# Prompt attention on one core: the value products of the selected and local branches as two 64-query halves on the column halves of the TensorE array

## The edit

Each value product of the selected and local branches is written as two products, of queries 0 to 63 and 64 to 127. Each takes 64 columns of `pT` as its stationary operand and writes to the 64 PSUM partitions of its queries. The moving operand (64 columns of `v_nat`) is the same for both. A no-op stands between the waits and the first of the products. The compressed branch is left as it was.

```diff
                 if br == CMP:
                     ins = pe.matmul(o_ps[:, g, br, :], pT[u % 2][0:NC_P, 0, :], vc_p[:, own(g)], start=True, stop=True)
                 else:
+                    pe.nop(nofuse=True)
                     for m, t in enumerate(tiles):
-                        ins = pe.matmul(o_ps[:, g, br, :], pT[u % 2][:, m, :], v_nat[:, t, br, own(g)],
-                                        start=(m == 0), stop=(m == len(tiles) - 1))
+                        for rows in (own(0), own(1)):
+                            ins = pe.matmul(o_ps[rows, g, br, :], pT[u % 2][:, m, rows], v_nat[:, t, br, own(g)],
+                                            start=(m == 0), stop=(m == len(tiles) - 1))
                 ins.then_inc(pv_done, 1)
```

## The computation

```python
s = jnp.einsum('bchgd,bchkrd->bchgkr', qc, kg) * SCALE          # selected branch
prob = _masked_softmax(s..., mask...)
return jnp.einsum('bchgkr,bchkrd->bchgd', prob.astype(vg.dtype), vg)
...
s = jnp.einsum('bnqhgd,bnkhd->bnqhgk', qg, kband) * SCALE       # local window
prob = _masked_softmax(s, mask[None, :, :, None, None, :])
o = jnp.einsum('bnqhgk,bnkhd->bnqhgd', prob.astype(vband.dtype), vband)
...
o = g[..., 0:1] * o_cmp + g[..., 1:2] * o_slc + g[..., 2:3] * o_win
```

## Where the time went without the edit

| | |
|---|---|
| median of 3 runs | 2678.54 us (2676.04 to 2688.17) |
| the profiled execution's own time | 2676.09 us |
| its span | 2673.5 us |
| TensorE matmuls, whole span | 2387.7 us busy (89%) |
| VectorE, whole span | 1159.6 us busy (43%) |
| value products of the change (L2227) | 1056 records, 148.0 us busy |
| prompt attention | from about 995 to 1340 us of the span |

### Profiler output for the unedited kernel

How to read it: one execution, slowest core, us unless ns; L and a number is a source line. 1 busy time by engine, 2 the same in 40 slices (tenths; PEclk the granted TensorE clock), 3 DMA queues, 4 the chain that set the end, 5 groups by cost and what they waited for, 6 DMA issues and landing times. The chain is left out here.

```text
span 2673.5 us, 44380 instructions
## 1 busy us (share of the span) xinstructions
PE 2387.7 (89%) x17738; PEld 2036.8 (76%) x17738; DVE 1159.6 (43%) x2119; ACT 787.5 (29%) x1505; POOL 212.6 (8%) x285
## 2 busy tenths in 40 slices
PE   4994975999977769999969999897999998999998
PEld 2552765999964458888838888643999998999998
DVE  1552783455534457777722111122222122555554
ACT  1121133344423334545420101011211112444442
POOL 0000231111011223110000000010000000000000
PEclk9997976999958978999979999998999999999999
DMA  5004211333224530000020111221211112112122
GB/s 193 28 0 148 48 29 68 114 138 128 80 115 186 226 117 1 1 1 1 1 63 24 48 47 24 79 79 59 73 39 47 43 43 90 41 48 74 42 79 75
DMA packets 133725, 183.22 MB, mean 69 GB/s; under 512 B 21952, under 2 KB 111745, under 8 KB 125089
## 3 DMA queue, kind: packets, MB, share of 16 engines
q1 hardware_dynamic: 114624, 91.09, 11.9%
q0 software_dynamic: 13664, 85.46, 8.4%
q10 hardware_dynamic: 5312, 4.96, 0.5%
HBM read 162.46 MB, written 23.16 MB: 69 GB/s over the span
## 5 line engine op out<-in xcount | busy, mean ns | idle before, releaser
L2941 DVE TENSOR_TENSOR f_a_lo<-aT,f_a_hi 128x1088 fp32r<-128x1088 f32 x128 | 164.2, 1290 | 100.4 <-ACT f_a_hi L2903 99.2
L1288 PE MATMUL c_h_ps<-c_xT_hi,c_w_hi 64*128 64x256 f32 (+1 forms) x1152 | 199.1, 312 | 0.9 <-ACT c_xb L1415 0.6
L1288 PE MATMUL c_h_ps<-c_xT_lo,c_w_hi 64*128 64x256 f32 (+1 forms) x1152 | 187.6, 292 | 0.0
L1288 PE MATMUL c_h_ps<-c_xT_hi,c_w_lo 64*128 64x256 f32 (+1 forms) x1152 | 187.5, 292 | 0.0
L2874 PE MATMUL f_ps<-f_a_hi,f_w_hi 128*128 128x384 f32 (+1 forms) x768 | 171.9, 332 | 11.0 <-DVE f_a_lo L2941 11.0
L2718 PE MATMUL e_ps<-e_h_hi,e_w_hi 128*128 128x384 f32 (+1 forms) x768 | 170.0, 329 | 11.6 <-DVE e_h_lo L2765 11.6
L2903 ACT ACTIVATE f_a_hi<-aT 128x1088 fp32r<-128x1088 f32 x128 | 141.8, 1112 | 120.3 <-PE f_ps L2874 120.1
L2874 PE MATMUL f_ps<-f_a_lo,f_w_hi 128*128 128x384 f32 (+1 forms) x768 | 170.1, 329 | 0.0
L2874 PE MATMUL f_ps<-f_a_hi,f_w_lo 128*128 128x384 f32 (+1 forms) x768 | 170.1, 329 | 0.0
L2718 PE MATMUL e_ps<-e_h_hi,e_w_lo 128*128 128x384 f32 (+1 forms) x768 | 169.7, 329 | 0.0
L2718 PE MATMUL e_ps<-e_h_lo,e_w_hi 128*128 128x384 f32 (+1 forms) x768 | 169.7, 329 | 0.0
(11 more groups left out here) (469 smaller groups left out, 4860.4 us busy)
## 6 DMA issues: line engine op xcount, KB each, us to landing
aT<-in_w_ffn SPq DMA_DIRECT2D x32, 512.0 KB, 4.0
f_w<-in_w_ffn SPq DMA_DIRECT2D x32, 512.0 KB, 3.5
m_w_g<-in_w_in SPq DMA_DIRECT2D x16, 512.0 KB, 5.2
w_qkv<-in_w_in SPq DMA_DIRECT2D x8, 652.0 KB, 19.8
scratch_x<-o_x POOLq DMA_DIRECT2D x9, 512.0 KB, 4.9
hT<-scratch_x POOLq DMA_DIRECT2D x4, 1152.0 KB, 7.1
scratch_hT_kept<-hT SPq DMA_DIRECT2D x1, 4352.0 KB, 19.5
hT<-scratch_hT_kept SPq DMA_DIRECT2D x1, 4352.0 KB, 14.9
```

What stands on the lines that cost most here:

```text
L1288: ins = pe.matmul(h_ps[:, h, 0:n], w1_parts[wp][rows, v, 2 * c + l + CS * half, :], xT[c % RING][xp][rows, l * n + half:l * n + half + n], ...
L2941: dve.tensor_tensor(a_lo[n % AB][:], aT[:, KC * c + k, :], a_hi[n % AB][:].bitcast(F32), ALU.subtract).then_inc(a_split, 1)
```

## Forecast, written ahead of the run

TensorE was taken to bound the prompt attention; 58 us less work, with about 20 us given back and a little for 128 no-ops, made the stage 38 us shorter: 2640 us, range 2620 to 2668 us.

## Measured

Change in run time: -0.54%.

The kernel with the halves takes 2669.68 us (median of 14 runs, 2658.98 to 2674.53), against 2679.72 us for the kernel before (14 runs beside them). The ratio is 0.9946, with a 95% interval of 0.9928 to 0.9964: about 10 us or half a per cent faster, where 38 us were forecast.

The account below looks back on a forecast made before the run.

Parts of the forecast that it names:

- Two halves side by side: Value products: two half products together need about 0.11 us per key tile, where the full-width product needs 0.22 us.
- The fear that the halves would run one behind the other: Value products: halves in sequence make 0.30 us per key tile, 42 us more, about 2720 us; chance of slower 0.06.
- The size of the work removed: TensorE's value products: 528 x 0.11 = 58 us of work lost, all in the order that bounds the stage.
- What gives it back: Attention stage: about 20 of 58 us returned, as VectorE must be busy for 264 us and its operations wait.
- TensorE as the bound: Prompt attention: TensorE bounds it, busy for 75 of 80 us in middle stretches and 322 of the stage's 345 us.

## Afterwards

### Why the prediction was wrong

The forecast was 38 us faster; measured were about 10 us (ratio 0.9946). The main cause, in two parts: the halves take only about 25 us out of TensorE's order instead of 58 (an estimate from the step times below), since each branch of each query tile pays for going into the divided array and out of it again; and of those 25 us some 15 are swallowed, because the chain of scores, mask, maximum, exponential and copy through VectorE and ScalarE, called the ring here, takes nearly as long as TensorE's order did. A query tile is 128 queries and has four branches with these products (selected and local, two groups); a key tile is 128 keys, with one product. Query tiles are counted from 0 within a head.

- **Two halves side by side: right.** The prediction said that two half products would need about 0.11 us for a key tile where the full-width product needs 0.22. Measured: 0.031 us from record to record, four records to a key tile, 0.124 us. The fear that the halves would run one behind the other did not come true. The Trainium skill's TensorEngine Tiling (Array Packing), Theoretical Speedup, gives up to a factor of 2 for a dimension of at most 64; the trace has 0.224 to 0.124 us, a factor of 1.8.

- **The size of the work removed: the step that failed.** The sum was 528 products of 0.11 us, 58 us, with nothing for the seams, that is for going into the divided array and out of it. The seams have a price. The step from a score record to the first product went from a median of 0.112 to 0.207 us, and the step from the last product to a transpose from 0.112 to 0.153 by the median. For a branch of n key tiles, full width takes (2n - 1) x 0.112 us from its first record to its last and the halves (4n - 1) x 0.031; with the steps in and out the saving is 0.10n - 0.22 us. Of the 0.22 us, 0.14 are the longer steps in and out; the other 0.08 are there because the last record of a branch is followed by the step out and not by a faster record. Over 528 products in 128 such branches the formula gives 53 - 28 = 25 us, which even with nothing given back would have made about 2655 us and not 2640. With the masks left out and the maximum taken over 64 columns alone, TensorE was busy for all of a long query tile in both forms. There, query tiles of 20, 22 and 24 products were 1.08, 1.25 and 1.45 us shorter with the halves; the formula gives 1.1, 1.3 and 1.5, and 0.10 us for each product alone would have made 2.0, 2.2 and 2.4. The whole kernels were 25 us apart in that form (2628.72 and 2653.84, one run each), but that this equals the estimate is partly luck, as the attention makes only 17 us of it in the traces. Short branches gain least: by this formula one of two key tiles gains nothing. The no-op is not the cause: without it the step in stayed at 0.207 us, and the time at 2669.05 us.

- **What lies at the seam.** The traces show the time of the step, not what the array does in it. The Trainium skill, TensorEngine Tiling (Array Packing), Key Properties, says that "Changing tiling mode (not just tile) drains the TensorE". The trace agrees as to where the cost sits: 0.207 instead of 0.112 us into the column halves.

- **What gives it back: the right mechanism, mis-sized.** The prediction gave back 20 of 58 us to VectorE and to the waits between engines, from VectorE's sum of 264 busy us in a stage that would have been 287, and let 38 us through; of the 25 us really taken out about 10 came through. A sum of busy times is a floor for an engine whose queue never waits, and this one does. VectorE can take a maximum only when scores are there, ScalarE exponentiates after that and copies transposes in the same queue, and TensorE cannot transpose into a buffer that has not been copied out. In query tile 6 of the first head, seven products took 0.68 us less and the wait behind them was 0.65 us longer; from VectorE's maximum through exponential and copy to the transpose behind that wait it was 2.82 us before and 2.81 after. Tiles 4 to 6 lost only 0.26 to 0.38 us each, and stood at 11.28, 12.01 and 12.74 us. At full width, with 400 of the 528 products left out altogether, these tiles still took 10.88 us (tile 4; 11.55 before) and 12.15 us (tile 6; 13.11 before) where the clock was full, with TensorE busy for three quarters of them. With VectorE's mask additions left out, which takes no work from TensorE, full width took 2672.13 us and the halves 2639.91: their distance went from 10 to about 30 us (in tiles 4 to 7, at full clock, from 8.7 to 16 us), and on tile 5 of the third head from 0.28 to 1.02 us. So the work of VectorE in that ring is a large part of what the gain ran into.

- **TensorE as the bound: only in part.** TensorE was busy for 97% of a long query tile before (11.89 of 12.29 us). Yet with the masks left out and the maximum shortened the same full-width tile took 11.72 us, all of it TensorE's, so about half a microsecond of it belonged to the ring even before. The premise that all work taken from TensorE comes out of the order that bounds the stage was too strong: waits of the ring stood in these tiles already, and some of them grew when products were removed.

- **The clock, not priced.** In the profiled execution the query tiles 1 to 3 of the four heads took 4.0 us longer than before, at a granted clock of 0.89 to 0.91 in the stretches around them instead of 0.94 to 0.96. In the profiled execution without the no-op they were 3.9 us shorter than before. Over the recorded runs the granted clock of the whole kernel was not lower with the halves: 0.925 to 0.935 in ten runs without the no-op, beside 0.918 to 0.930 in 19 runs of the kernel before. So this is a swing of several us between executions, and no steady cost of the change shows; the gain of 10 us is of the size that the tiles at full clock show (8.7 us in tiles 4 to 7).

What stays open is which operation of the ring would be the best to shorten in a kernel that keeps its masks, and what part of the 0.14 us that a branch spends more on its steps in and out goes to a drain, what to weight loads; and why the last query tile of a head keeps more of its gain (1.16 to 1.44 us) than those before it. No run here tells these apart.

### What to carry to other kernels

Splitting a narrow product over the column halves pays per product and costs per switch: here it saves 0.10 us a product and costs 0.22 us a branch, so count how often the instruction stream goes into and out of the divided form before multiplying the saving by the number of products. Before pricing a cut to the busiest engine, look for the second bound in the longest repeated piece (here a query tile): the wait that already stands behind the work to be cut (0.35 us, ended by another engine's copy) says that a cut there lengthens the wait. To learn which engine holds the gain, take work off that engine in both versions and see whether their distance grows.

### What the runs showed of the hardware that was not expected

- Consecutive records on the two column halves come every 0.031 us, but the first of them after full-width work comes at 0.207 us instead of 0.112, and full-width work after them at 0.153 instead of 0.112.
- In the one execution with three quarters of these products left out, TensorE was busy for 66 to 67 of 80 us in two middle stretches (75 before), and the granted clock there was 0.73 and 0.79 (a mix of the levels 2.4 and 1.2 GHz) where it was 0.94 before. The attention took 351 us from its first to its last TensorE record, against 349 before, with 400 products of 0.22 us removed. What brought the clock down, this one execution does not show.
